# One trunk layer on eight cores: feed-forward products in three one-pass terms, and turned copies made in the WKV stage

## What was changed

There are two parts. In the feed-forward the weights come as 33 units of 1 MB in one order (`FfnUnits`), through nine raw slots; ScalarE copies each to F32R (`hi`), VectorE subtracts (`lo`), both in rings of three, and TensorE does three one-pass products for each float32 product of before. The input h2 and the turned hidden block are split in the same way. In the WKV input the turns, their ScalarE copies and their stores are gone, and the values are stored by channel; in the WKV stage two new steps for each tile, TB (B and K) and TA (A and values), turn what was loaded by channel, at the head of `applied`, and ScalarE writes the result over the loaded planes. The values of the first two own tiles are kept in unused halves of `y`, in place of a second load.

```diff
+class FfnUnits:
+
+
+
+    COLS, SLOTS_RAW, SLOTS_HI = KD * BLK // 2, 9, 3
+
+    def __init__(self, nc, sem, ctx, io):
+        self.io = io
+        order_of = []
+        for n in range(UP_BLOCKS):
+            order_of += [("up", n, 0), ("up", n, 1)] + ([("down", n - 2, 0)] if n >= 2 else [])
+        self.units = order_of + [("down", UP_BLOCKS - 2, 0), ("down", UP_BLOCKS - 1, 0)]
+        self.at = {key: u for u, key in enumerate(self.units)}
+        self.arrived = [sem(f"fu_in{s}") for s in range(self.SLOTS_RAW)]
+        self.high, self.low, self.used = sem("fu_high"), sem("fu_low"), sem("fu_used")
+        self.raw = ctx.enter_context(nc.sbuf_tensor("fu_raw", [P, self.SLOTS_RAW, self.COLS], F32))
+
+    def load(self, sp, u):
+        s = u % self.SLOTS_RAW
+        if u >= self.SLOTS_RAW:
+            sp.wait_ge(self.low, u - self.SLOTS_RAW + 1)
+        kind, n, half = self.units[u]
+        src = self.io["w_gu"][n][:, self.COLS * half:self.COLS * (half + 1)] if kind == "up" else self.io["w_down"][n]
+        sp.dma_start(self.raw[:, s, :], src).then_inc(self.arrived[s], 16)
+
+    def round_unit(self, act, hi, u):
+        act.wait_ge(self.arrived[u % self.SLOTS_RAW], 16 * (u // self.SLOTS_RAW) + 16)
+        if u >= self.SLOTS_HI:
+            act.wait_ge(self.used, u - self.SLOTS_HI + 1)
+        act.activation(hi[:, u % self.SLOTS_HI, :], self.raw[:, u % self.SLOTS_RAW, :], ACT.Copy).then_inc(self.high, 1)
+
+    def low_part(self, dve, hi, lo, u):
+        dve.wait_ge(self.high, u + 1)
+        dve.tensor_tensor(lo[:, u % self.SLOTS_HI, :], self.raw[:, u % self.SLOTS_RAW, :],
+                          hi[:, u % self.SLOTS_HI, :].bitcast(F32), ALU.subtract).then_inc(self.low, 1)
+
+    def parts(self, pe, hi, lo, u):
+        pe.wait_ge(self.low, u + 1)
+        return (tiles_of(part[:, u % self.SLOTS_HI, :], BLK) for part in (hi, lo))
...
-    TURNS, LOGITS = ("turn_b", "turn_k", "turn_a", "turn_v", "turn_own"), ("w", "a", "own_wa")
+    LOGITS = ("w", "a", "own_wa")
     RING = 4
     SEQUENCE = [(0, x) for x in LOGITS]
-    for n in range(PAIRS + 1):
-        SEQUENCE += [(n, "norm")] if n < PAIRS else []
-        SEQUENCE += [(n - 1, x) for x in TURNS] if n >= 1 else []
-        SEQUENCE += [(n, "bonus")] if n < PAIRS else []
+    for n in range(PAIRS):
+        SEQUENCE += [(n, "norm"), (n, "bonus")]
...
+                sp.wait_ge(a_done, 3 * n + 3)
+                sp.dma_start(stored.val[:, half, :, j, :].rearrange("u p t -> p u t"), tiles_of(v_[:, s, :])).then_inc(chan_out[s], 16)
...
-            def turns(n):
-                s = n % 2
-                for name, src, made in (("turn_b", hat[:, s, B_HAT, :], bhat), ("turn_k", hat[:, s, K_HAT, :], khat),
-                                        ("turn_a", hat[:, s, A_HAT, :], ahat), ("turn_v", v_[:, s, :], None)):
-                    free(n, name)
-                    if made is not None:
-                        pe.wait_ge(made, n + 1)
-                    for c in range(SLOTS):
-                        last = pe.transpose(bank(n, name)[:, P * c:P * c + P], src[:, P * c:P * c + P], g.ident)
-                    last.then_inc(b_full, 1)
-                free(n, "turn_own")
-                for i, q in enumerate((B_HAT, K_HAT, A_HAT)):
-                    last = pe.transpose(bank(n, "turn_own")[:, P * i:P * i + P], hat[:, s, q, T:E], g.ident)
-                last.then_inc(b_full, 1)
-
...
-                if n >= 1:
-                    turns(n - 1)
...
-            def take_turned(n):
-                s = n % 2
-                if n >= 2:
-                    act.wait_ge(tok_out[s], 16 * TOK_STORES * (n // 2))
-                for x, name in enumerate(TURNS):
-                    lo, hi = (0, 3 * OWN) if name == "turn_own" else (0, T)
-                    act.wait_ge(b_full, use(n, name) + 1)
-                    act.activation(tb[:, s, x, lo:hi], bank(n, name)[:, lo:hi], ACT.Copy).then_inc(b_act, 1)
...
-        return [(x, c) for x in ("Z", "V", "T") for c in (a, b)] + turned + [(x, c) for x in ("X", "R", "W") for c in (a, b)]
+        return [(x, c) for c in (a, b) for x in ("TB", "TA")] + [(x, c) for x in ("Z", "V", "T") for c in (a, b)] + turned + [(x, c) for x in ("X", "R", "W") for c in (a, b)]
...
+        vals = [y[:, d, D // 2:D].rearrange("p (j m) -> p j m", m=P) for d in (0, 1)]
+        val_at = lambda c: vals[c - N_FAR] if N_FAR <= c < N_FAR + 2 else tok_slot(c)[:, V_PLANE]
...
-                load_val(tok_slot(c)[:, 3], c, tok_in[c % B_RING])
-                sp.dma_start(tok_slot(c)[:, TOK_B:TOK_A + 1], stored.tok[:, u, half].rearrange("q p j m -> p q j m"))\
+                load_val(tok_slot(c)[:, V_PLANE], c, tok_in[c % B_RING])
+                sp.dma_start(tok_slot(c)[:, A_HAT:K_HAT + 1], stored.chan[:, u, half].rearrange("q p j t -> p q j t"))\
...
+                elif x in ("TB", "TA"):
+                    pe.wait_ge(tok_in[c % B_RING], 16 * TOK_LOADS * (c // B_RING + 1))
+                    for i, q in enumerate((B_HAT, K_HAT) if x == "TB" else (A_HAT, V_PLANE)):
+                        for j in range(HALF_PAIRS):
+                            last = pe.transpose(ps[:, at[key] % RING, i, P * j:P * j + P], tok_slot(c)[:, q, j, :], g.ident)
                 elif x == "Z":
                     pe.wait_ge(ww_in[c % B_RING], 16 * 4 * (c // B_RING + 1))
                     pe.wait_ge(dve_done, DVE["NT", c])
                     last = straight(key, (token(nt[:, c, :]), token(ww[:, c % B_RING, PLAIN, :])))
                 elif x == "V":
-                    pe.wait_ge(tok_in[c % B_RING], 16 * TOK_LOADS * (c // B_RING + 1))
+                    pe.wait_ge(act_done, ACTS["TA", c])
                     pe.wait_ge(dve_done, DVE["KT", c])
-                    val = tok_slot(c)[:, 3]
+                    val = val_at(c)
...
+                if x in ("TB", "TA"):
+                    slot, got = tok_slot(c), ps[:, at[key] % RING].rearrange("p b (j m) -> p b j m", m=P)
+                    if x == "TB":
+                        act.activation(slot[:, B_HAT:K_HAT + 1], got, ACT.Copy).then_inc(act_done, 1)
+                    elif N_FAR <= c < N_FAR + 2:
+                        act.activation(slot[:, A_HAT], got[:, 0], ACT.Copy)
+                        act.activation(val_at(c), got[:, 1], ACT.Copy).then_inc(act_done, 1)
+                    else:
+                        act.activation(slot[:, A_HAT:V_PLANE + 1:V_PLANE - A_HAT], got, ACT.Copy).then_inc(act_done, 1)
                     continue
...
+            for u in range(units.SLOTS_RAW):
+                units.load(sp, u)
...
+            def go_up(n, half):
+                wh, wl = units.parts(pe, hi, lo, units.at["up", n, half])
+                if half == 0 and n >= 2:
+                    pe.wait_ge(hidden_done, n - 1)
+                for i in range(KD // 2):
+                    k = KD // 2 * half + i
+                    for term, (a, b) in enumerate(((x_hi, wh), (x_lo, wh), (x_hi, wl))):
+                        last = pe.matmul(pu[:, n % 2, :], a[:, k, :], b[:, i, :], start=(k == 0 and term == 0),
+                                         stop=(k == KD - 1 and term == 2))
+                last.then_inc(units.used, 1)
+
             def sum_up(n):
-                pe.wait_ge(taken, n + 1)
-                wt = down.arrived(pe, n)
+                wh, wl = units.parts(pe, hi, lo, units.at["down", n, 0])
+                pe.wait_ge(parted, n + 1)
                 for j in range(PER):
-                    for half in range(HALVES):
-                        last = pe.matmul(po[:, half, :], hid_t[:, n % 2, j, :], wt[:, HALVES * j + half, :],
-                                         start=(n == 0 and j == 0), stop=(n == N - 1 and j == PER - 1))
-                last.then_inc(down.used, 1)
-
+                    for term, (a, b) in enumerate(((hid_hi, wh), (hid_lo, wh), (hid_hi, wl))):
...
+            def silu_of(n):
+                act.wait_ge(units.used, used_by("up", n))
                 if n >= 2:
                     act.wait_ge(hidden_done, n - 1)
                 act.activation(silu[:, n % 2, :], pu[:, n % 2, 0:UPB], ACT.Silu).then_inc(silu_done, 1)
                 if n >= 1:
                     take(n - 1)
...
+            units.round_unit(act, hi, 0)
+            act.activation(x_hi[:, :, :], h2, ACT.Copy).then_inc(rounded, 1)
+            for u in range(1, len(units.units) + units.SLOTS_HI):
+                if u in up_done:
+                    silu_of(up_done[u])
+                if u < len(units.units):
+                    units.round_unit(act, hi, u)
...
+            def part(n):
+                dve.wait_ge(taken, n + 1)
+                dve.tensor_tensor(hid_lo[:, n % 2, :, :], tiles_of(pt[:, n % 2, 0:PER * P]), hid_hi[:, n % 2, :, :].bitcast(F32),
+                                  ALU.subtract).then_inc(parted, 1)
...
+            dve.wait_ge(rounded, 1)
```

(103 more changed lines are left out.)

22 lines of the change are left out of this document (3 added, 19 removed).

## What the kernel has to compute

```python
def trunk_layer(x, mod, on_grid, ssm_f, ssm_b, wkv_f, wkv_b, p):
    ...
    h = rmsnorm(x, p['norm1_w']) * (1 + sc1) + sh1
    proj = h @ p['w_in']
    ...
    y_m, ssm_f, ssm_b = mamba_branch(z, xbc, dt_raw, ssm_f, ssm_b, p)
    shifted = qshift_grid(rw) if on_grid else qshift_seq(rw)
    y_r, wkv_f, wkv_b = rwkv_branch(rw, shifted, wkv_f, wkv_b, p)
    ...
    h = rmsnorm(x, p['norm2_w']) * (1 + sc2) + sh2
    gg, uu = jnp.split(h @ p['w_gu'], 2, axis=-1)       # 1024 -> 2 x 2816
    x = x + gt2 * ((jax.nn.silu(gg) * uu) @ p['w_down'])  # 2816 -> 1024
    return x, ssm_f, ssm_b, wkv_f, wkv_b

# rwkv_branch, the recurrence of one direction:
def step(s, inp):
    rt, wt, kt, vt, kkt, at = inp
    sa = jnp.einsum('dbhij,dbhj->dbhi', s, -kkt)
    s = s * wt[..., None, :] + sa[..., None] * (kkt * at)[..., None, :] + vt[..., None] * kt[..., None, :]
    return s, jnp.einsum('dbhij,dbhj->dbhi', s, rt)
```

## The kernel as it stood

| | |
|---|---|
| median of 3 runs | 1124.11 us (1123.23 to 1131.05) |
| the profiled execution's own time | 1134.88 us |
| its span on the slowest core (core 5) | 1133.1 us |
| spans of the 8 cores | 1099.8 to 1133.1 us |
| TensorE matmul busy | 892.5 us, 79% |
| VectorE, ScalarE, GpSimd busy | 534.0, 272.8, 233.7 us |
| HBM read, written | 160.44 MB, 25.99 MB |
| TensorE busy from 500 to 600 us (WKV input) | 91.2 us, granted clock 0.99 |
| TensorE busy from 600 to 900 us (WKV) | 194.8 us |
| TensorE busy from 1020 to 1133 us (feed-forward) | 99.1 us, granted clock 0.97 |

### One profiled run, no edit

One profiled execution on the slowest core, in us unless ns is written; L12 is line 12 of the kernel. 1 busy time (PEld: TensorE's weight loads), 2 busy tenths in 40 slices (PEclk: granted clock), 3 DMA queues, 4 the chain that ended last, 5 costly groups with the idle time before them and its releaser, 6 DMA issues. The chain is left out here.

```text
span 1133.1 us, 16775 instructions; the slowest of 8 cores (1099.8 to 1133.1 us)
## 1 busy us (share of the span) xinstructions
PE 892.5 (79%) x6905; PEld 556.6 (49%) x6905; DVE 534.0 (47%) x878; ACT 272.8 (24%) x510; POOL 233.7 (21%) x319
## 2 busy tenths in 40 slices
PE   5869999978688589999991557588577765979996
PEld 2448888953344354555551333265437764434442
DVE  0537777513488824778772269545105533110001
ACT  0053333112342014575662000011011112020001
POOL 1161111100356202233232008500008400000000
PEclk9868888759688789999996767789799886989998
DMA  9532222172865221566527985835743226935771
GB/s 271 174 93 77 83 83 75 38 232 81 237 202 168 93 103 66 178 205 198 172 84 218 306 242 162 296 95 197 237 106 98 60 96 209 374 159 222 264 294 74
DMA packets 101388, 187.52 MB, mean 165 GB/s; under 512 B 36032, under 2 KB 73216, under 8 KB 93760
## 3 DMA queue, kind: packets, MB, share of 16 engines
q1 hardware_dynamic: 99584, 161.28, 44.9%
q10 hardware_dynamic: 1728, 25.17, 6.2%
HBM read 160.44 MB, written 25.99 MB: 165 GB/s over the span
## 5 line engine op out<-in xcount | busy, mean ns | idle before, releaser
L144 PE MATMUL rw_pa<-h,rw_w 128*128 128x512 f32 (+1 forms) x384 | 129.4, 495 | 5.3 <-PEq L2246 5.3
L144 PEld LDWEIGHTS rw_pa<-h,rw_w 128*128 128x128 f32 x384 | 64.9, 198 | 63.5 <-issue 63.5
L151 PE MATMUL ff_pu<-up_w,h 128*128 128x512 f32 x176 | 79.7, 608 | 6.4 <-DMA up_w<-in_w_gu 3.2
L252 PE MATMUL ada_ps<-ada_w,ada_wide 128*128 128x512 f32 x128 | 62.6, 649 | 25.2 <-DMA ada_w<-in_w_ada 25.2
L136 PE MATMUL cv_ps<-h_hi,cv_w_hi 128*128 128x512 f32 x160 | 71.8, 448 | 12.4 <-POOL h_lo L387 11.1
L136 PE MATMUL cv_ps<-h_lo,cv_w_hi 128*128 128x512 f32 x160 | 69.2, 433 | 0.0
L136 PE MATMUL cv_ps<-h_hi,cv_w_lo 128*128 128x512 f32 x160 | 69.2, 432 | 0.0
L545 DVE SCALAR_TENSOR_TENSOR cv_acc<-cv_pad,vec,cv_acc 128x512 f32<-128x512 f32 (+1 forms) x96 | 65.7, 684 | 4.0 <-POOL cv_pad L451 1.1
L151 PEld LDWEIGHTS ff_pu<-up_w,h 128*128 128x128 f32 x176 | 33.5, 194 | 50.8 <-issue 42.8
L2215 DVE TENSOR_TENSOR ff_hid<-ff_silu,ff_pu 128x256 f32<-128x256 f32 x11 | 4.6, 421 | 112.3 <-ACT ff_silu L2202 112.3
L252 PEld LDWEIGHTS ada_ps<-ada_w,ada_wide 128*128 128x128 f32 x128 | 26.2, 209 | 58.0 <-issue 53.9
(11 more groups left out here) (345 smaller groups left out, 1752.7 us busy)
## 6 DMA issues: line engine op xcount, KB each, us to landing
up_w<-in_w_gu SPq DMA_DIRECT2D x11, 2048.0 KB, 11.2
ada_w<-in_w_ada SPq DMA_DIRECT2D x8, 2048.0 KB, 15.0
wk_ring<-in_w_m ACTq DMA_DIRECT2D x8, 2048.0 KB, 11.0
rw_w<-in_w_rkv SPq DMA_DIRECT2D x8, 1664.0 KB, 7.9
cv_w_raw<-in_w_xbc SPq DMA_DIRECT2D x24, 512.0 KB, 3.5
dn_w<-in_w_down SPq DMA_DIRECT2D x11, 1024.0 KB, 6.3
dt_z_w<-in_w_z SPq DMA_DIRECT2D x4, 2048.0 KB, 14.6
wk_ring<-in_w_ada ACTq DMA_DIRECT2D x4, 2048.0 KB, 12.8
```

Source lines behind the costliest of these rows:

```text
L144: last = pe.matmul(out, w[:, k, :], x[:, k, cols], start=(k == 0), stop=(k == KD - 1))
L151: last = pe.matmul(out, x[:, k, 0:OWN], w[:, k, :], start=(first and k == 0), stop=(final and k == k_tiles - 1))
L252: last = pe.matmul(self.ps[:, n % self.banks, :], self.wide[:, k, :], wt[:, k, :], start=(k == 0), stop=(k == KD - 1))
```

## Timing with the edit

New time over old: 0.9653, so faster.

| | before | after |
|---|---|---|
| median | 1123.67 us (4 runs) | 1088.0 us (4 runs) |
| ratio | | 0.9653, 95% interval 0.9583 to 0.9723 |
| the profiled execution's own time | 1134.88 us | 1081.47 us |
| its span on the slowest core | 1133.1 us | 1079.7 us |

The medians differ by 35.7 us. One of the four executions of after took 1148.18 us, with all cores of one die at a lower granted clock, and the ratio leaves it out. Without such executions, the mean span of the eight cores is 1109.4 us before (eight further executions) and 1072.3 us after (three), 37.1 us less.

The account below looks back on a forecast made before the run. TensorE was taken to bound two of the three changed stages and to wait in places in the WKV stage; 1124 − 10 (feed-forward) − 24 (WKV input) + 17 (WKV) = 1107 us, range 1084 to 1130.

Parts of the forecast that it names:

- The step: WKV input: its 152 turns vanish, 22.7 us of TensorE and up to 11.8 us of idle; counted as −24 us.
- the full-clock case: Feed-forward: if the clock stayed near full, 396 products would cost 86 us and the time be near 1088 us.
- The start of the split: Feed-forward start: a chain of rounding and subtraction, about 7 us, partly in place of the 6.4 us idle before.
- gaps: WKV stage: TensorE worked only 1.7 of 10 us between 800 and 810 us; turns ahead of Z fill some.
- The load that is now needed earlier: WKV stage: the token load is now needed before Z; counted within the net +17 us.
- the copies that the next product was to wait for: WKV stage: 20 evictions that the next product waits for, beside 22 us of turns, within net +17 us.
- The way to the other side: Whole kernel at 1144 us: WKV copies paid in full (+32 us), input stage returns only 12, feed-forward gains nothing; slower 0.13.
- the three-deep ring of parts: Feed-forward, in the 1144 us case: it stalls on its ring of split weight parts and gains nothing.
- the 12 feared: WKV input, in the 1144 us case: the stage, held by VectorE, gives back only 12 us.

## Review

### Why the prediction had the direction right and the size too small

The forecast was 1107 us: 1124, less 10 in the feed-forward and 24 in the WKV input, plus 17 in the WKV stage. Measured was 1088.0, inside the stated range of 1084 to 1130, with twice the forecast gain: 35.7 us against 17. Two terms were mis-sized: the price of a one-pass product in the feed-forward, and the idle time of TensorE that takes up the turns in the WKV stage. In the profiled executions the stages give −17.8 (mix and feed-forward), −27.1 and +6.0 us, and −6.1 us fell in stages whose code did not change; that last difference is one between executions.

**The main cause** of the measured outcome is TensorE work taken off the path in two stages where TensorE was the limit. In the WKV input stage 152 turns of 128x128 and 40 copies left: the stage went from 213.8 to 186.7 us, and with the turns and copies put back and only their stores left out it took 209.2 us. In the feed-forward three one-pass products replaced each float32 product: with everything else of the change kept and the products in float32, the feed-forward took 128.5 us on every core; with the three terms it takes 105.7 us at full clock. In the same stage TensorE's busy time is 117.7 us with float32 products and 94.8 us with the three terms. The moved turns cost the WKV stage only about 6 us.

**WKV input, forecast −24 us, measured −27.1.** The step, 22.7 us of TensorE work and part of the 11.8 us of waits around it, was right: turns and copies measured 22.5 us. The stores, which the sum did not count, are about 4.6 us more.

**Feed-forward, forecast −10 us, measured −17.8 and at full clock −21.5: the mis-sized price.** The three-term price was read from the convolution of one core, 72 products in 19.23 us, 0.267 us each, at a granted clock of 0.81. That core was not typical. The same stretch of the kernel before on core 0 (length, busy time of PE, PEld, ACT, clock, DMA share, GB/s):

```profile
120.00:140.00 20.00, 17.70 (x76) 13.63 (x75) 1.80 (x3) 1.00 0.24 79
```

At a clock of 1.00 a product costs 17.70 / 76 = 0.233 us, and 396 cost 92 us and not 106. The feed-forward of after bears it out: TensorE was busy 94.8 us on core 0, of which 4.2 us are the turns of the hidden blocks, so 90.6 us for the 396. On core 4, at 0.81, it was 109.0 less 4.8, 104.2 us, what the prediction had. In the execution that was read, cores 4 and 5 alone ran the convolution at 0.81; the page was that of core 5, the slowest, and it was the slowest partly for this reason (it reached the WKV input at 418.0 us, the six cores at full clock at 399.2 to 406.4). The prediction did give the full-clock case a time, 1088 us, without making it the forecast. That this is the measured time is in part luck: it kept +17 us for the WKV stage, where +6.0 was measured, and had the feed-forward at about −30 us, where −21.5 was measured at full clock, and the two errors cancel. Of the five profiled executions with the three-term feed-forward only that of after had cores at 0.81 there, two of eight; in the other four all cores took 105.5 to 106.2 us.

Two smaller terms were off. The ring of 1 MB units took away waits for the weights, which the sum did not count, and is worth 5.2 us by itself. The start of the split was counted with about 3 us net, 7 us in part for waits that were there before, and measured +6.5 us net. At full clock the sum is −5.2 − 22.8 + 6.5 = −21.5 us. On the two cores of after at 0.81, mix and feed-forward took 170.4 us against 175.5 before, −5 us: the forecast of −10 fits neither group.

The Trainium skill, TensorE: Matmul & The Clock Gate, in the section Seeing it yourself, says that three cores of a die with dense matmuls bring the whole die to 13/16 of the clock, and advises to reckon with that rate when all cores are busy. The level agrees with the traces (0.81). The rest does not in the profiled executions: with all eight cores dense, the feed-forward ran at 1.00 on cores 6 and 7 while their neighbours 4 and 5 had 0.81, and at 1.00 on all eight cores in the kernel with the feed-forward part alone. Here the measurement decides.

**WKV, forecast +17 us, measured +6.0.** The forecast set 22 us for the turns, gave the copies that follow them no price of their own, and came to 17, so it took off about 5 us net for gaps. The turns were 22.7 us of TensorE, mean of the cores, as forecast, and its busy time rose by 19.9 us. The mis-sized term is the gaps that take them up: about 5 us were counted, and TensorE's idle time in the stage fell by 14.0 us, from 93.4 to 79.4. Most of it went at the products that, among others, read the solved triangular blocks: TensorE waited there 37.4 us before and 15.4 after. The load that is now needed earlier is real, 9.5 us of waits, and it is part of this balance; the copies that the next product was to wait for cost it 0.3 us. With the turns left out (and the products of the stage on other data) the stage took 306.1 us, and the wait was back at 37.6 us. With the turns moved behind the first of these products the stage took 322.9 us against 315.6, and TensorE was idle 82.7 us, some 4 us more than the 76.9 to 79.4 with the turns in front. So their place in front of that wait is worth about 4 us of the 14.0; what takes up the other 10 was not tried apart. Executions with the same WKV code differ by some 3 us either way, so the cost of the turns, 6.0 us, is good to that. Why the solved blocks come late was not tried.

**The way to the other side did not come.** Nothing stalled on the three-deep ring of parts: after the first product TensorE has no wait listed in the feed-forward, and the WKV input gave back 27.1 us and not the 12 feared. But little is left. On core 0 from 985 to 1005 us TensorE was busy 20.00 of 20 us, VectorE 17.98, ScalarE 15.07 and the DMA engines at a share of 1.00 with 338 GB/s.

### What to carry to other kernels

A price read from a dense stretch holds for the clock of the core it was read on: look at the same stretch on all cores before using it, above all when the page shown is that of the slowest core. Work moved to another stage costs what is left of it once the idle time there has absorbed it: here 6 us of some 20, so add up the idle time of the whole stage on that engine, and not only one gap of it. When a split makes one engine cheaper, count the chain ahead of its first instruction as a cost of its own; here it was 6.5 us against 22.8 gained.

### What the runs showed of the hardware that was not expected

- Two cores of one die, 4 and 5, ran the dense one-pass stretches at a granted clock of 0.81 in some executions (the convolution in the profile of before and in the one with the turned copies alone, the feed-forward in that of after), while all other cores had 1.00. With it the feed-forward takes 120.3 instead of 105.6 us. TensorE's busy time there grew by 15% (94.8 to 109.0 us), less than the 23% between the two clocks; why was not tried. The float32 feed-forward showed no core at 0.81: its lowest mean, over 35 us from 1003 us on, was 0.95. What chooses those two cores was not tried.
- Three one-pass terms of 512 columns cost 3 x 0.217 = 0.65 us at a clock of 1.00 (20 us over 92 instructions, the few turns counted as products; 0.69 us by the whole stage, 3 x 90.6 / 396), against 118.5 / 132 = 0.90 us for a float32 product at the same clock.
- At the rate of the one-pass terms 1 MB of weights is used every 2.9 us (94.8 us for 33 units), and the DMA engines are busy all the time: share 0.99 to 1.00 at 329 to 345 GB/s on each core from 1003 to 1038 us, in the kernel with the feed-forward part alone. TensorE has no wait for them.
